# Expert weights in transfers of two ring slots, with neighbouring rows in one partition

### Which function is being tuned?

```python
logits = (t @ w_router + b_router)
top_v, top_e = lax.top_k(logits, TOP_K)          # 4 of 32
gates = jax.nn.softmax(top_v, axis=-1)
...
def expert_block(args):
    xb, e = args
    hh = xb @ w1[e] + b1[e]                      # w1[e]: 1024 x 2048
    glu, lin = jnp.split(hh, 2, axis=-1)
    glu = jnp.minimum(glu, SWIGLU_LIMIT)
    lin = jnp.clip(lin, -SWIGLU_LIMIT, SWIGLU_LIMIT)
    act = glu * jax.nn.sigmoid(SWIGLU_ALPHA * glu) * (lin + 1.0)
    return act @ w2[e] + b2[e]                   # w2[e]: 1024 x 1024
```

### What was edited?

One transfer fills two neighbouring slots. For w1 a partition takes two neighbouring rows (256 rows over 128 partitions), for w2 four neighbouring rows, so that each partition's part is one run of 16 KB in memory and in SBUF. The contraction order over rows changes accordingly: the gather puts every other column of a 256-column stretch into one tile, the transposes of the activation take every fourth column, and the w2 loop takes its operands in the new order. SyncE waits for the second of two slots before it issues; TensorE waits on a transfer at the first of two slots. The load of one expert slot that was issued in the middle of the attention is gone from there and comes with its neighbour.

```diff
-        def load_expert_unit(eng, e, j):
+        def load_expert_units(eng, e, j):
             s, q = (j + PRE) % SLOTS, j % EXP_UNITS
             e = e + j // EXP_UNITS
+            both = cells(s * SLOT, (s + 2) * SLOT)
             if q < W1_UNITS:
-                return eng.dma_start(slot[s], w1[e, q * P:(q + 1) * P, :]).then_inc(ring_in[s], 16)
-            q -= W1_UNITS
-            return eng.dma_start(slot[s].rearrange("p (h c) -> p h c", h=2),
-                                 w2[e, :, :].rearrange("(h j p) c -> j p h c", h=2, p=P)[q]).then_inc(ring_in[s], 16)
+                src = w1[e, q * P:(q + 2) * P, :].rearrange("(p r) c -> p (r c)", r=2)
+            else:
+                src = w2[e, (q - W1_UNITS) * 256:(q - W1_UNITS + 2) * 256, :].rearrange("(p r) c -> p (r c)", r=4)
+            return eng.dma_start(both, src).then_inc(ring_in[s], 16)
...
-                if u == U_OUT + PRE + 4:
-                    for j in range(HELD + 4, SLOTS - PRE):
-                        load_expert_unit(sp, 0, j)
...
-                for j in range(first, BODY * EXP_UNITS):
-                    sp.wait_ge(units_used, g * (BODY * EXP_UNITS) + j - SLOTS + 1)
-                    load_expert_unit(sp, i * BODY, j)
+                for j in range(first, BODY * EXP_UNITS, 2):
+                    sp.wait_ge(units_used, g * (BODY * EXP_UNITS) + j + 1 - SLOTS + 1)
+                    load_expert_units(sp, i * BODY, j)
-            for u in range(U_XO - PRE, U_XO):
-                wait_unit_used(sp, u)
-                load_expert_unit(sp, 0, SLOTS - PRE + u % PRE)
-            for j, u in enumerate((U_XO + 1, U_XO + 2) + (U_XO + 3,) * (HELD + 2)):
-                wait_unit_used(sp, u)
-                load_expert_unit(sp, 0, j)
+            for u in range(U_XO - PRE, U_XO, 2):
+                wait_unit_used(sp, u + 1)
+                load_expert_units(sp, 0, SLOTS - PRE + u % PRE)
+            wait_unit_used(sp, U_XO + 2)
+            load_expert_units(sp, 0, 0)
+            wait_unit_used(sp, U_XO + 3)
+            for j in range(2, SLOTS - PRE, 2):
+                load_expert_units(sp, 0, j)
...
+                            cols_d = slice(256 * (d // 2) + d % 2, 256 * (d // 2) + 256, 2)
                             last = t.matmul(ps[4 + d // 4][:, (d % 4) * P:(d % 4 + 1) * P],
-                                            hx[:, s, tt, d * P:(d + 1) * P], sel[:, tt, :],
+                                            hx[:, s, tt, cols_d], sel[:, tt, :],
...
-                        pe.wait_ge(ring_in[s], (BODY * EXP_UNITS // SLOTS * g + (fills(s) + fill + 1)) * 16)
+                        if u % 2 == 0:
+                            pe.wait_ge(ring_in[s], (BODY * EXP_UNITS // SLOTS * g + (fills(s) + fill + 1)) * 16)
...
-                        last = t.transpose(ps[4][:, a * P:(a + 1) * P], act[:, a * P:(a + 1) * P], ident)
+                        last = t.transpose(ps[4][:, a * P:(a + 1) * P], act[:, a:512:4], ident)
...
-                        w = expert_unit(W1_UNITS + a).rearrange("p (h c) -> p h c", h=2)
-                        for cg in range(2):
+                        w = expert_unit(W1_UNITS + a).rearrange("p (r c) -> p r c", r=2)
+                        cg = a // 2
+                        for b in range(2):
                             for ds in range(2):
-                                last = t.matmul(ps[2][CAP * ds:CAP * ds + CAP, :],
-                                                actT[:, a * P + CAP * cg:a * P + CAP * cg + CAP],
-                                                w[:, cg, 512 * ds:512 * ds + 512], start=(a == 0 and cg == 0),
-                                                stop=(a == W2_UNITS - 1 and cg == 1))
+                                at = (2 * (a % 2) + b) * P + CAP * cg
+                                last = t.matmul(ps[2][CAP * ds:CAP * ds + CAP, :], actT[:, at:at + CAP],
+                                                w[:, b, 512 * ds:512 * ds + 512], start=(a == 0 and b == 0),
+                                                stop=(a == W2_UNITS - 1 and b == 1))
```

### What does the profiler show before the change?

How to read it: one execution, slowest core, us unless ns; L and a number is a source line. 1 busy time by engine, 2 the same in 40 slices (tenths; PEclk the granted TensorE clock), 3 DMA queues, 4 the chain that set the end, 5 groups by cost and what they waited for, 6 DMA issues and landing times.

```text
span 1338.0 us, 17364 instructions
## 1 busy us (share of the span) xinstructions
PE 1202.9 (90%) x6754; PEld 598.5 (45%) x6754; DVE 431.9 (32%) x811; ACT 199.1 (15%) x338; POOL 140.2 (10%) x100
## 2 busy tenths in 40 slices
PE   5999998878589999999999899999999899999995
PEld 3778788856443434334343332323233332323231
DVE  2464879465742121321213122121203122121203
ACT  2441210120311111111111110101110110111012
POOL 7102177451300000000000000000000000000000
PEclk9999999878889999999999999999999999999998
DMA  9631369586659999999999999999999999999993
GB/s 321 202 126 64 131 204 304 168 295 270 262 215 395 416 418 419 418 418 418 418 416 417 417 418 418 418 418 419 418 416 417 417 418 418 419 418 418 419 416 147
DMA packets 123892, 467.05 MB, mean 349 GB/s; under 512 B 7440, under 2 KB 54064, under 8 KB 90864
## 3 DMA queue, kind: packets, MB, share of 16 engines
q1 hardware_dynamic: 116848, 455.37, 85.4%
q0 software_dynamic: 1616, 6.65, 1.6%
q10 hardware_dynamic: 5392, 4.54, 1.1%
HBM read 460.84 MB, written 5.70 MB: 349 GB/s over the span
## 4 chain that ended last, share of the span: by engine, by line
PE 48%; DMA 33%; DVE 7%; SPq 7%; issue 2%; ACT 1%; POOL 0%; DVEq 0%; ACTq 0%
DMA ring<-w 32%; PE bank L1609 16%; PE bank L1264 9%; PE bank L1641 7%; SPq L303 7%; PE bank L1428 4%; PE bank L1585 4%; PE bank L1565 2%; DVE split L936 2%; DVE rest L983 1%; DMA ring<-w_in 1%; DVE rest L1007 1%; PE bank L1494 1%; PE bank L1628 1%; DVE rest L958 1%
## 5 line engine op out<-in xcount | busy, mean ns | idle before, releaser
L1609 PE MATMUL bank<-ring,rest 128*64 128x512 f32 x2048 | 462.9, 596 | 28.5 <-DMA ring<-w 26.0
L1609 PEld LDWEIGHTS bank<-ring,rest 128*64 128x64 f32 x2048 | 139.5, 136 | 331.8 <-issue 237.1
L1641 PE MATMUL bank<-ring,rest 128*64 128x512 f32 x1024 | 226.8, 595 | 16.4 <-ACT rest L721 16.4
L1200 DVE TENSOR_SCALAR rest<-bank 128x512 f32<-128x512 f32 x32 | 22.1, 692 | 521.2 <-PE bank L1609 521.2
L1264 PE MATMUL bank<-rest,ring 128*128 128x288 f32 (+1 forms) x512 | 126.2, 407 | 16.1 <-DMA ring<-w_in 16.1
L1179 DVE TENSOR_TENSOR rest<-rest,bank 128x512 f32<-128x512 f32 (+1 forms) x102 | 67.0, 681 | 226.1 <-PE bank L1585 226.0
L1641 PEld LDWEIGHTS bank<-ring,rest 128*64 128x64 f32 x1024 | 70.7, 137 | 151.8 <-issue 127.6
L1264 PEld LDWEIGHTS bank<-rest,ring 128*128 128x128 f32 x512 | 98.6, 194 | 41.1 <-DMA ring<-w_in 16.1
L1585 PE MATMUL bank<-rest 128*128 128x512 f32 (+1 forms) x204 | 98.4, 611 | 1.3 <-ACT rest L729 1.3
L717 ACT ACTIVATE rest<-rest 128x512 f32<-128x512 f32 x32 | 20.1, 630 | 518.8 <-DVE rest L1200 518.8
L1428 PE MATMUL bank<-split 128*128 128x288 f32 x576 | 84.0, 308 | 12.3 <-DVE split L985 7.3
(11 more groups left out here) (295 smaller groups left out, 747.7 us busy)
## 6 DMA issues: line engine op xcount, KB each, us to landing
ring<-w SPq DMA_DIRECT2D x384, 1024.0 KB, 21.7
ring<-w_in SPq DMA_DIRECT2D x12, 1024.0 KB, 13.3
ring<-k_t SPq DMA_DIRECT2D x8, 1024.0 KB, 5.7
ring<-v_c SPq DMA_DIRECT2D x8, 1024.0 KB, 13.2
ring<-w_xk SPq DMA_DIRECT2D x4, 1024.0 KB, 5.0
ring<-w_xv SPq DMA_DIRECT2D x4, 1024.0 KB, 5.0
ring<-w_out SPq DMA_DIRECT2D x4, 1024.0 KB, 6.3
ring<-w_xq SPq DMA_DIRECT2D x4, 1024.0 KB, 6.4
```

Source lines behind the costliest of these rows:

```text
L1609: last = t.matmul(out, slots[:, k, :], w[:, col], start=False, stop=(k == KT - 1))
L1641: last = t.matmul(ps[2][CAP * ds:CAP * ds + CAP, :], actT[:, a * P + CAP * cg:a * P + CAP * cg + CAP], w[:, cg, 512 * ds:512 * ds + 512], ...
```

### How long did it take before?

| | before |
|---|---|
| median of 3 runs | 1340.21 us (1337.11 to 1340.66) |
| the profiled execution | 1339.73 us |
| its span | 1338.0 us |
| TensorE matmul busy | 1202.9 us (90%) |
| VectorE, ScalarE, GpSimd busy | 431.9, 199.1, 140.2 us |
| mean granted TensorE clock | 0.975 |
| all DMA | 467.05 MB, mean 349 GB/s |
| expert weight transfers | 384 of 1024 KB, median 21.7 us from issue to landing |

### Did it help?

Run time went down by 1.4%.

| | before | after |
|---|---|---|
| median | 1338.66 us (1336.94 to 1340.66, 4 runs) | 1319.78 us (1318.86 to 1322.35, 4 runs) |
| ratio | | 0.9861, 95% interval 0.9843 to 0.9878 |
| span of the profiled execution | 1338.0 us | 1317.1 us |
| packets of all DMA | 123892 | 79859 |

A forecast was written before the change was run, and what follows sets the result against it. The prediction took DMA streaming of expert weights as the bound: 29 us saved, less about 2 us at the loop's head and 1.8 us at the end, gives 25 us off, less a few for strided reads: 1317 us, range 1303 to 1338.

The forecast's parts named there:

- That DMA sets the end and TensorE has some room: Expert loop: 27.7 us per expert at TensorE's own pace, 30.1 us where DMA feeds it, so DMA sets the end.
- That the gain comes of fewer packets: Expert weight stream: 16 KB runs for w1 and w2 save packets, each costing about 11 ns beyond its bytes.
- The size of that gain, 29 us: Weight stream behind the first ring filling: about 245 w1 and 123 w2 slots save 12 + 17 = 29 us.
- 422 and 407 GB/s: Weight stream before the change, in 2.5 us slices: w1 (8 KB rows) near 422, w2 (4 KB rows) near 407.
- 11 ns of a packet: Weight stream: w2 slots take 2.575 us against 2.485 with eight more packets per engine, so about 11 ns each.
- the halved number of transfers: Weight stream: with 16 KB runs and half as many transfers, an estimated 4.86 us per pair of slots.
- What transfers of two slots give back: Expert loop: about 2 us at its head waiting for two slots, 1.8 us more matmuls after the last w1 pair.
- the rival with 1378 us: Gather and transposes: strided weight loads take twice the time, TensorE limits at 30.5 us per expert; any slower outcome given 0.13.
- 2 us off for the reads: Gather and transposes: strided reads near TensorE's floor of 1288 to 1298 us take "a few" from the 25 us gain.

### Why was the prediction right, and which term it sized too large?

The main cause of the outcome is the length of the unbroken runs that the DMA engines move, one run to a packet. The expert weights stream without a pause, DMA is what TensorE waits for last, and each data packet costs about 9.3 ns beside its bytes. With runs of 16 KB in place of 8 KB (w1) and 4 KB (w2) the stream went from 418 to 428 GB/s, and the kernel from 1338.66 to 1319.78 us. The predicted time was 1317 us, in a range from 1303 to 1338.

1. That DMA sets the end and TensorE has some room: right. After the change the weight loads of the w1 matmuls waited 21.9 us for DMA between 900 and 1200 us in place of 45.9 us, and the chain still waited for a w1 transfer until 1282.14 us.

2. That the gain comes of fewer packets: right. With the old runs in transfers of two slots the kernel took 1341.55 us (ratio to before 1.0034), so the number of transfers is not it. With runs of 16 KB and as many transfers as before, over the even and the odd partitions, it took 1321.66 us (0.9863), the gain of the whole change. With neighbouring rows in a partition but runs of 4 KB in SBUF it took 1361.32 us (1.017), so it is not where the rows lie in memory.

3. The size of that gain, 29 us: too large, and this is the step that missed. The prediction read 422 and 407 GB/s for w1 and w2 from slices of 2.5 us and made 11 ns of a packet out of the difference. The 407 was the poor reading: with runs of 4 KB in all transfers the rate over 300 us was 410 GB/s, and 422 with 410 gives 9 ns. It also credited the halved number of transfers with a little (4.86 us per pair of slots). Measured over 300 us a packet costs 9.3 ns, the number of transfers nothing that shows, and a pair takes 4.90 us (2.097 MB at 428 GB/s). Per slot of 1 MB this is 0.037 us less for w1 (four packets per engine) and 0.112 us for w2 (twelve); for 245 slots of w1 and 123 of w2, 9 + 14 = 23 us. At 11 ns the same packets would be 27 us, so 4 of the 6 us too much came of the price of a packet and 2 of the credit for the transfers and of rounding. The stretch from the head of the expert loop to the last wait for w1 bears the 23 us out: 924.9 us with transfers of two slots and old runs, 903.0 us after the change, 22 us less. With runs of 16 KB for w1 alone the ratio over that kernel was 0.9929, 9.5 us less, near w1's share.

4. What transfers of two slots give back, about 2 us at the head and 1.8 us at the end: right. In the profiles, with old runs, it is 2.1 us in that stretch, where the stopped stream restarts 5.6 us after the loop begins in place of 3.6, and 1.7 us in the part behind it (34.8 against 33.1 us), where two slots' matmuls follow the last w1 transfer (3.65 us in place of 1.94). Together they are 3.8 us; that kernel was 3.4 us slower by its median (1341.55 against 1338.19 us) and 4.5 us by the ratio 1.0034.

5. That strided reads might make TensorE the limit, the rival with 1378 us: it did not happen. The gather of every other bfloat16 column took 4.14 us as before. The four transposes of every fourth float32 column went from 0.67 to 0.76 us; their weight loads went from 140 to 209 ns (medians). That is 0.1 us per expert, hidden where TensorE waits for weights.

So the sum is 23 - 4 = 19 us, against 18.9 us measured. The prediction had 29 - 4 = 25 us and took 2 us off for the reads, which in the stream cost nothing that shows: 23 us off the 1340.21 us it started from. It was thus 4 us too large, and 1.5 us of that were made good by luck, as the kernel before measured 1338.66 us in the comparison; the 2.8 us between 1317 and 1319.78 us are what is left. The profiles differ by 20.9 us, since the expert loop also began 3 us earlier in the one after the change. Most of that is not shown to belong to the change: at about 303 us, ahead of the first expert transfer of either, the kernel after and the one with even and odd partitions do the same work and were already 2.6 us apart (302.54 and 305.18 us), and with the moved load alone put into the kernel before the time was unchanged (1.0003, interval 0.9994 to 1.0012).

### What carries over to other kernels?

When a stage streams without a pause and TensorE waits for it (here 418 GB/s at a DMA share of 1.02), count its data packets in a window of the trace and set them against the bytes; two kernels with different runs give the cost of a packet, and with it what longer runs can bring at most (here 428 GB/s with 16 KB runs, and by extrapolation 435 without any packet cost). Slices as short as one transfer tell that there is an effect, but size it badly: 407 GB/s read for 4 KB runs was 410 over 300 us. The matmuls in a window can mislead too, where some come in bursts; the waits for DMA in it tell more. Rows of a matmul's contraction can be dealt to partitions in any order, so long runs often cost only a strided read elsewhere, and having two ring slots wait for each other cost 0.3% here (1341.55 against 1338.19 us), which has to be paid from the gain.

### What did the runs show of the hardware?

- A data packet from memory to SBUF costs 9.3 ns beside its bytes. As bytes of the stream not moved it is 254 a packet where w1's runs go from 8 to 4 KB and 249 where they go from 16 to 8 KB, which is the same within 0.03 MB of a window. The rate without that cost, an estimate worked out from the windows, is 16 x 27.18 = 434.9 GB/s. The Trainium skill, in "DMA: Bandwidth & Descriptors", section "Where 436 GB/s comes from", derives 435.2 GB/s for the 16 ports on the side of SBUF; the estimate from the runs agrees.
- With several transfers queued (before, one of 1 MB landed 23.0 us after its issue, while the stream needs 2.5 us for it), 1 MB and 2 MB apiece move the same bytes in 300 us (125.31 and 125.32 MB): neither issue nor completion shows.
- Transfers that each cover the lower or the upper 64 partitions ran at 216 GB/s and the kernel took 2206.43 us; transfers that each cover the even or the odd partitions, with the same runs and the same number, ran at 429 GB/s and it took 1321.66 us. What counts here is which partitions a transfer covers: both kernels cover 64 at a time. The Trainium skill, in "SBUF — State Buffer", section "Door 1: The DMA port swizzle (why `[64,N]` ≈ `[32,N]`)", gives partitions 0 to 63 only 8 of the 16 ports, with about 218 GB/s at most; the 216 GB/s agree. Its section "Can I just issue two DMAs to hit both halves?" says: "The only way to hit all 16 ports is one transfer spanning all 128 partitions." Here each transfer covered 64 partitions, every other one, and the stream ran at 429 GB/s, above what that page gives for 8 ports; the measurement decides.
- Reading every second bfloat16 column or every fourth float32 column as the stationary operand cost nothing in the first case and 0.02 us per matmul in the second: 4.14 us for 72 gather matmuls in both kernels, with weight loads of 98 ns in both, and 0.76 against 0.67 us for four transposes, with weight loads of 209 against 140 ns.
